# A block's expert results stored by one transfer instead of two

**Trace summary.** One profiled execution on the slowest core, in us unless ns is written; L12 is line 12 of the kernel. 1 busy time (PEld: TensorE's weight loads), 2 busy tenths in 40 slices (PEclk: granted clock), 3 DMA queues, 4 the chain that ended last, 5 costly groups with the idle time before them and its releaser, 6 DMA issues.

```text
span 2922.9 us, 38902 instructions
## 1 busy us (share of the span) xinstructions
PE 2771.5 (95%) x12680; PEld 1659.6 (57%) x12680; DVE 1557.5 (53%) x3128; ACT 971.2 (33%) x1830; POOL 115.1 (4%) x171
## 2 busy tenths in 40 slices
PE   7899999999999999999999989999998999998998
PEld 5676678888778678888877763332322332321332
DVE  5894788876783566334385544343333333432435
ACT  4733442223563444222333322222222232222222
POOL 0000000000000003000010000000000000000002
PEclk8999999999999999999999979999999999999999
DMA  8261246764323026342323079789899779899898
GB/s 267 72 205 55 73 119 207 229 189 131 107 86 87 15 58 191 105 120 79 97 73 107 1 271 410 278 340 410 320 410 410 314 304 410 321 410 410 345 387 313
DMA packets 398913, 638.19 MB, mean 218 GB/s; under 512 B 34576, under 2 KB 284560, under 8 KB 398816
## 3 DMA queue, kind: packets, MB, share of 16 engines
q1 hardware_dynamic: 381024, 590.80, 56.2%
q0 software_dynamic: 9376, 31.14, 3.1%
q10 hardware_dynamic: 8416, 14.95, 1.5%
HBM read 610.79 MB, written 26.02 MB: 218 GB/s over the span
## 4 chain that ended last, share of the span: by engine, by line
PE 69%; DMA 9%; DVE 8%; ACT 5%; SPq 5%; issue 3%; POOL 0%; POOLq 0%; ACTq 0%; DVEq 0%
PE bank L2766 24%; PE bank L216 13%; PE bank L218 12%; PE bank L217 12%; DMA ring<-w_down 6%; SPq L2571 4%; DMA ring<-w_gate 2%; DVE WLO L168 2%; PE bank L1223 1%; PE bank L1224 1%; ACT WHI L158 1%; PE bank L1264 1%; PE bank L2760 1%; DVE acc L617 1%; PE bank L1257 0%
## 5 line engine op out<-in xcount | busy, mean ns | idle before, releaser
L2766 PE MATMUL bank<-ring,xT 128*64 128x512 f32 x3200 | 728.2, 597 | 24.7 <-DMA ring<-w_up 12.8
L216 PE MATMUL bank<-HH,WHI 128*128 128x512 f32 x1344 | 541.6, 403 | 29.2 <-DVE WLO L168 22.0
L218 PE MATMUL bank<-HH,WLO 128*128 128x512 f32 x1344 | 529.7, 394 | 0.0
L217 PE MATMUL bank<-HL,WHI 128*128 128x512 f32 x1344 | 529.7, 394 | 0.0
L2766 PEld LDWEIGHTS bank<-ring,xT 128*64 128x64 f32 x3200 | 220.6, 137 | 495.5 <-issue 365.1
L2766 PE MATMUL bank<-ring,hT 128*64 128x512 f32 x1600 | 369.8, 598 | 26.3 <-DMA ring<-w_down 25.7
L168 DVE TENSOR_TENSOR WLO<-RAW,WHI 128x2048 fp32r<-128x2048 f32 (+1 forms) x132 | 281.7, 2134 | 105.1 <-ACT WHI L158 104.9
L216 PEld LDWEIGHTS bank<-HH,WHI 128*128 128x128 f32 x1344 | 256.4, 191 | 92.7 <-DVE WLO L168 28.2
L217 PEld LDWEIGHTS bank<-HL,WHI 128*128 128x128 f32 x1344 | 257.0, 191 | 54.9 <-issue 2.9
L218 PEld LDWEIGHTS bank<-HH,WLO 128*128 128x128 f32 x1344 | 256.3, 191 | 55.0
L158 ACT ACTIVATE WHI<-RAW 128x2048 fp32r<-128x2048 f32 (+1 forms) x132 | 234.5, 1777 | 158.5 <-PE bank L218 127.7
(11 more groups left out here) (482 smaller groups left out, 2835.2 us busy)
## 6 DMA issues: line engine op xcount, KB each, us to landing
ring<-w_gate SPq DMA_DIRECT2D x256, 512.0 KB, 11.3
ring<-w_up SPq DMA_DIRECT2D x256, 512.0 KB, 15.5
ring<-w_down SPq DMA_DIRECT2D x256, 512.0 KB, 15.4
RAW<-w_ffn_in SPq DMA_DIRECT2D x88, 512.0 KB, 5.2
RAW<-w_ada SPq DMA_DIRECT2D x40, 1024.0 KB, 5.2
RAW<-w_in SPq DMA_DIRECT2D x37, 1024.0 KB, 5.5
RAW<-w_ffn_out SPq DMA_DIRECT2D x32, 704.0 KB, 4.6
expert_results<-ysb ACTq DMA_DIRECT2D x98, 128.0 KB, 5.5
```

The source lines that it names most:

```text
L216: pe.matmul(out, lhi, rhi, start=start, stop=False)
L217: pe.matmul(out, lhi, rlo, start=False, stop=False)
L218: return pe.matmul(out, llo, rhi, start=False, stop=stop)
L2766: ins = pe.matmul(out[halves(h), :], xT[:, k % 4, halves(k // 4)], m["ring"][:, c, h * 512:(h + 1) * 512], start=False, stop=k == KD - 1)
```

**Timings so far.**

| what | value |
|---|---|
| time, median of 3 | 2921.87 us (2920.65 to 2923.53) |
| the profiled execution's own time | 2924.61 us |
| its span | 2922.9 us |
| mean granted TensorE clock, share of full speed | 0.981 |
| TensorE busy, share of the span | 95% |
| chain that ended last: TensorE / DMA / SyncE's queue | 69% / 9% / 5% |
| first and last store of the loop | 1754.3 and 2871.7 us |
| one issue of a store on ScalarE's queue, median | 492 ns |

**Reference program.**

```python
logits = xt @ w_router + b_router                 # 32 experts
top_vals, top_idx = lax.top_k(logits, 4)
top_gates = softmax(top_vals)
# tokens sorted by expert, each expert's group padded to whole blocks
def expert_block(xb, e):
    gate = minimum(xb @ w_gate[e] + b_gate[e], 7.0)
    up = clip(xb @ w_up[e] + b_up[e], -7.0, 7.0)
    glu = gate * sigmoid(1.702 * gate)
    return (glu * (up + 1.0)) @ w_down[e] + b_down[e]
y_buf = lax.map(expert_block, (x_buf, block_expert))
out = segment_sum(y_buf * gate_buf, tok_buf)      # four rows of y_buf for each token
```

**Change tried.** The two stores of a block, each of 64 partitions and one half of the columns, become one store of all 128 partitions. Its source is the whole tile, 128 by 512; its destination is written as 2 by 64 by 512: the half is the outermost dimension, then the row, then the column. The counts that are waited for go from 32 to 16 a block.

```diff
@@ moe_sp
-    sp.wait_ge(sg.sem["mo_y"], count * 32).then_inc(sg.sem["mo_end"], 1)
+    sp.wait_ge(sg.sem["mo_y"], count * 16).then_inc(sg.sem["mo_end"], 1)
@@ moe_act
-    def store(i, h):
-        return act.dma_start(W["ybuf"][bass.ds(i * BLK - BLK, BLK), h * 512:(h + 1) * 512], m["ysb"][h * BLK:(h + 1) * BLK, :])
+    def store(i):
+        return act.dma_start(W["ybuf"][bass.ds(i * BLK - BLK, BLK), :].rearrange("p (h n) -> h p n", h=2), m["ysb"][:])
...
-    act.nop().then_inc(sg.sem["mo_y"], 32)
+    act.nop().then_inc(sg.sem["mo_y"], 16)
     with act.Fori(1, count) as i:
         block(i)
         act.wait_ge(*sg.event("ycopy", loop=i, back=1))
-        for h in range(2):
-            store(i, h).then_inc(*sg.inc("mo_y", also=[("stored", None)], n=16))
+        store(i).then_inc(*sg.inc("mo_y", also=[("stored", None)], n=16))
```

**Effect.** New time over old: 1.0594, so slower.

The kernel became slower: 3095.18 us (median of 4, 3093.09 to 3098.88) against 2922.7 us, a ratio of 1.0594 with a 95% interval of 1.0581 to 1.0606, or 172 us more.

What follows compares the result with a forecast made beforehand. TensorE and the DMA engines were taken to share the limit. Two engines get 4.5 us more per block, 220 us over 49 blocks; with part absorbed by slack the loop grows by 140 us, giving 3060 us, range 2985 to 3140.

Steps and rivals of the forecast that it cites:

- How the transfer is dealt out: Store's transfer: dealt out by its outermost count, 2, so two of 16 engines carry 64 rows each, where each carried 8.
- The price of a block: Stores in the loop: 56 more rows at 80 ns on each of two engines, 4.5 us a block, 220 over 49.
- the slack: DMA in the loop: 120 us of idle time in all, not all usable, so the loop grows by 140 us.
- The last store: Last store, on the path: took 5.79 us before and changes by 1 or 2 us.
- its own bound of 100 us: Loop: grows by 100 us if all the DMA's slack absorbs the stores' added time, by 220 if none.
- What the merging saved: ScalarE: one issue of 0.49 us a block falls away, off the path.

**Why the prediction was right.**

The forecast was 3060 us, in a range of 2985 to 3140; the kernel took 3095.18 us where it had taken 2922.7.

**The main cause.** The 172 us are time in which TensorE waits for weights that two DMA engines bring late. The one store's destination has the half, a count of 2, as its outermost dimension, and the transfer ran on two of the 16 DMA engines: its completions (small packets, one for each engine that takes part) are 2 a block where there were 32. Each of those two engines carried 64 rows of 2 KB for each block in place of 8, and a weight slot is complete only when its slowest engine has brought its part. With the same single transfer written with 128 rows outermost (its halves then lie in other places of the buffer) the kernel took 2921.68 us, as before; with the old two-dimensional stores cut into 62 and 2 rows, which also ran on two engines, it took 3097.31 us, as after.

**How the transfer is dealt out.** The prediction said that the outermost count decides, though no row of the kernel before showed a transfer with a small one. The counts of completions now show it: 64 rows or 128 give 16 engines, 2 halves give 2, and 62 rows give 2. The Trainium skill, page "DMA: Bandwidth & Descriptors", section "Why a DMA increments its semaphore by 16 and not by 1", states that the largest number of engines up to 16 is taken that divides the slowest dimension of both sides. By that rule these transfers use 16, 16, 2 and 2; the trace agrees in all four.

**The price of a block.** 56 more rows at 80 ns, 4.5 us, was the estimate. Blocks in a row that each load a new expert came 3.9 us later each (32.0 to 35.9 us), and with 28 more rows 1.8 us later (33.8 us), a little less than estimated. The rate accounts for it: in such a step each of the two engines carries 24 x 32 KB of weights, 64 x 2 KB of results and, as an even share, 16 KB of gathered rows, 0.934 MB in 35.9 us or 26.0 GB/s; before it was 0.819 MB in 32.0 us, 25.6 GB/s. 26 GB/s is also what each of the two moved when only they were left at work (52 GB/s together). So these two engines are busy throughout, and they are the limit.

**What the slack absorbed.** The prediction took the DMA's 120 us of idle time as one reserve, of which 80 would be used, and so put the loop's growth at 140 us between bounds of 100 and 220. From the first store to the last the loop grew by 163.7 us: 56 of the 220 were absorbed. The idle time is not one reserve, and the engines were full not only where every block loads a new expert. In 36 of the 49 steps from one block to the next they already stood at 409 or 410 GB/s, also in steps that TensorE bounded; all the growth lies there, and 36 x 4.5 = 162 us. In the 13 steps with idle time, at 25 to 345 GB/s, nothing grew, and what was left of their idle time helped no other step. With half of the rows put on two engines the kernel lost 86.6 us, half of 172, and the loop grew by 82.6 us (1117.4 to 1200.0). A common reserve that takes its share first, 56 us, would have left 220/2 - 56 = 54. Each of the six stretches of full steps lost about half as much as with all the rows (48% to 53%). This is read from the steps and was not tested by a run of its own; how the delay is shared out among the steps of a stretch, from nothing to 9.5 us, was not taken apart, nor why their mean, 4.6 us, lies above 3.9.

**The last store.** It was put at 1 or 2 us and cost 7.3: it landed after 13.09 us instead of 5.79. The prediction gave no reason for its figure: it counted neither the store's own time on two engines nor the loads that they still had to carry beside it. A store that met idle engines in the loop took 7.4 us from its issue (1907.46 us) to its last packet. That the rest of the 13.09 us is time given to the loads is argued from a stretch earlier in the loop, where the two engines alone were at work and carried rows of both a store and a load, and not measured by itself.

**The sum and its range.** Both misses, the slack and the last store, lie on the same side, so the forecast did not come out by errors that cancel. The lower end of the range, 2985, lies below the 3022 us that its own bound of 100 us gives, without a reason; the measured time is above both.

**What the merging saved.** One issue a block on ScalarE and half the completions were put at next to nothing. The single transfer over 16 engines, at 0.9996 of the time before (0.9987 to 1.0006), shows just that.

**What to carry to other kernels.**

Before two transfers are merged, look at the outermost dimension of both patterns as they are written: where it was a half, a count of 2, or 62 rows, the transfer here ran on two engines, and the weight loads that are spread over all 16 waited for those two. Count packets to see it: completions of a queue divided by its transfers are the engines in use, and a DMA rate that sits at a small multiple of one engine's rate (52 GB/s here) while TensorE waits says the same. When an uneven load is priced, ask for each block whether the engines were idle there; idle time elsewhere in the loop does not pay for it. A block that runs at TensorE's pace can still have a full DMA beside it (410 GB/s in steps of 21.26 us here), and then it has nothing to give.

**What the runs showed of the hardware that was not expected.**

The two engines gave no sign of a cost beyond their bytes: four transfers a block on two engines took as long as one (3097.31 us, a single run, and 3095.18 us), and the loss halved with the rows (86.6 of 172 us). Issues of loads on SyncE also grew: the median issue of a `w_up` load went from 333 to 939 ns and of a `w_down` load from 346 to 865 ns, so the sequencer was held while it issued. With the one transfer over 16 engines they stood at 333 and 346 ns again; with half of the rows on two engines they were 933 and 858 ns, though the loss was half. So the longer issue came with the uneven transfers, but its median does not follow the loss. That it was held by the queues of the two busy engines fits the trace, but no run tested it.
